# Delta heads of a hybrid block: the 16-row diagonal blocks of a triangular inverse, solved on VectorE instead of built up on TensorE

## The edit

The 16-row diagonal blocks of the inverse are now solved on VectorE by forward substitution, for all blocks of all four chunks at once: two blocks lie side by side in the 32 columns of a tile, a transpose brings the entries of L to where they are multiplied, and each of 15 rows takes one multiply and one sum. The result is written as XT; TensorE transposes it once, ScalarE copies that to X, and the block levels 3, 4 and 5 of the loop (sizes 16, 32, 64) stay on TensorE, all in j = 2. The decay terms of a head move from its j = 0 to the end of the unit before, the output of a head moves one unit later, and the turns are spread otherwise over the units.

```diff
+SOLVED = 16
+FIRST_LEVEL = 3
+UPDATES = LEVELS - 1 - FIRST_LEVEL
...
-            return range(*((0, 2), (2, 5), (5, 8), (8, 10))[j] if n == MANY else (2 * j, 2 * j + 2))
+            return range(*((0, 1), (1, 4), (4, 7), (7, 10))[j] if n == MANY else ((0, 1), (1, 3), (3, 5), (5, 8))[j])
...
-                if j == 0 and k == 12:
-                    pe.wait_ge(d_b0, h + 1)
+                if j == 1 and k == 6:
+                    pe.wait_ge(d_x, h * (UPDATES + 1) + 1)
+                    pe.wait_ge(d_kv, h + 1)
                     for c in range(4):
-                        mm = nc.tensor.transpose(bank4[3][:, c, :], cc(bt[0], c), ident)
-                    mm.then_inc(d_b0t, 1)
-                if j in (1, 2) and k in (0, 6, 11):
-                    lv = 3 * (j - 1) + (0, 6, 11).index(k)
-                    pe.wait_ge(d_x, h * LEVELS + lv + 1)
-                    pe.wait_ge(d_bt, h * (LEVELS - 1) + lv + 1)
+                        mm = nc.tensor.transpose(bank4[5][:, c, :], cc(XT, c), ident)
+                    mm.then_inc(d_xt, 1)
+                if j == 2 and k in (1, 6, 11):
+                    lv = FIRST_LEVEL + (1, 6, 11).index(k)
...
-                    if 0 < lv < LEVELS - 1:
+                    if lv > FIRST_LEVEL:
                         for c in range(4):
                             mm = nc.tensor.transpose(bank4[6][:, c, :], cc(X, c), ident)
                     mm.then_inc(d_t1, 1)
-                if j in (1, 2) and k in (2, 8, 13):
-                    lv = 3 * (j - 1) + (2, 8, 13).index(k)
+                if j == 2 and k in (3, 8, 13):
+                    lv = FIRST_LEVEL + (3, 8, 13).index(k)
...
+            def copy_inverse(h):
+
+                act.wait_ge(d_xt, h + 1)
+                nc.scalar.activation(X[:, :], bank[5][:, :], ACT.Copy).then_inc(d_xc, 1)
...
+            def decay_factors(h):
+
+                dve.wait_ge(d_egc, h + 1)
+                step(v.scalar_tensor_tensor(nbeg[:, :], bcol[:, :], -1.0, egc[:, :], ALU.mult, ALU.mult))
+                dve.wait_ge(d_dec, h + 1)
+                v.tensor_tensor(bt[0][:, :], dec[:, :], BB[:, :], ALU.mult).then_inc(d_bb, 1)
+
+            def solve_blocks(h):
+
+                dve.wait_ge(d_p1, h * 4 + 1)
+                dve.wait_ge(d_bb, h + 1)
+                step(v.tensor_tensor(bank[4][:, :], bank[4][:, :], bt[0][:, :], ALU.mult))
+                step.sync()
+                step(v.tensor_tensor(r4(bt[1]), bank4[4], b4(minus[:, :]), ALU.mult))
+                step(v.tensor_copy(solved[:, :, :], one32[:, :].unsqueeze(1).to_broadcast([P, 4, 32])))
+                step.sync()
+                step(v.tensor_reduce(packed_l[:, :, :], bt[1][:, :].rearrange("p (c g s) -> p c s g", c=4, s=SOLVED),
+                                     AX.X, ALU.add))
+                step.sync()
+                step(v.tensor_tensor(packed_l[:, :, :], packed_l[:, :, :],
+                                     one16[:, :].unsqueeze(1).to_broadcast([P, 4, SOLVED]), ALU.add))
+                step.sync()
+                step(v.transpose(known[:, :, :], packed_l[:, :, :].rearrange("p c s -> p (c s)").unsqueeze(2)
+                                 .to_broadcast([P, 4 * SOLVED, 32])))
+                step.sync()
+                of_row = known[:, :, :].rearrange("p (c s) (g j) -> p c s g j", c=4, g=2)
+                x = solved[:, :, :].rearrange("p c (g s) -> p c g s", g=2)
+                for i in range(1, SOLVED):
+                    step(v.tensor_tensor(terms[:, :, :, 0:i + 1], of_row[:, :, i, :, 0:i + 1], x[:, :, :, 0:i + 1], ALU.mult))
+                    step.sync()
+                    step(v.tensor_reduce(x[:, :, :, i], terms[:, :, :, 0:i + 1], AX.X, ALU.add))
+                    step.sync()
+                v.tensor_tensor(XT[:, :].rearrange("p (c a n) -> p c a n", c=4, a=4),
+                                solved[:, :, :].unsqueeze(2).to_broadcast([P, 4, 4, 32]),
+                                inside[:, :].rearrange("p (a n) -> p a n", a=4).unsqueeze(1).to_broadcast([P, 4, 4, 32]),
+                                ALU.mult).then_inc(d_x, 1)
...
+            def later_levels(h, p):
+
+                dve.wait_ge(d_eg, h + 1)
+                v.tensor_tensor(qd[:, :], dq[p][:, :], eg[:, :], ALU.mult).then_inc(d_in, 1)
+                for lv in (FIRST_LEVEL, FIRST_LEVEL + 1):
+                    v.tensor_tensor(r4(bt[(lv + 1) % 2]), bank4[4], level(lv + 1), ALU.mult).then_inc(d_bt, 1)
...
                     if not first:
+                        if j == 0:
+                            solve_blocks(h - 1)
                         delta_part(h - 1, 1 - p, j, turns_between(units, j), next_turn)
-                        next_turn()
+                        if j:
+                            next_turn()
...
                         if not first:
+                            if j == 0:
+                                query_decays(h - 1)
                             ahead_of_unit(h - 1, j)
...
+                        if j == 0 and not first:
+                            if not (isinstance(h, int) and h == 1):
+                                output(h - 2, p)
+                            later_levels(h - 1, 1 - p)
                     else:
+                        decay_terms(h)
                         if not first:
                             next_turn()
...
-                            output(h - 1, 1 - p)
+                        decay_factors(h)
                     if first:
                         turn_unit(c + j)
-                    elif j < 2:
-                        next_turn()
-                    assert not queue
+                    else:
+                        while queue:
+                            next_turn()
```

More of the change, by code:

```diff
@@ L79 @@
 MANY, FEW = 5, 4
-MANY_HEADS = 10
-C_MANY = TURN_A + TURN_G + TURN_0
-C_FEW = C_MANY + MANY * MANY_HEADS
+MANY_PAIRS, FEW_PAIRS = 5, 2
+C_ONE = TURN_A + TURN_G + TURN_0
+C_MANY = C_ONE + FEW
+C_FEW = C_MANY + 2 * MANY * MANY_PAIRS
 DBUF = 3
@@ L229, in hybrid_block @@
         dq, dk, dv, dz = zip(*[[dn(f"{x}{p}") for x in "qkvz"] for p in range(2)])
-        (cv, th, dsq, drs, BG, BB, eg, dec, qks, bt0, bt1, X, XT, T1, kdec, vb, qd) = [
-            dn(x) for x in ("cv", "th", "sq", "rs", "BG", "BB", "eg", "dec", "qks", "bt0", "bt1",
-                            "X", "XT", "T1", "kdec", "vb", "qd")]
-        bt = [bt0, bt1]
+        cv, th, dsq, drs, BG, BB, eg = [dn(x) for x in ("cv", "th", "sq", "rs", "BG", "BB", "eg")]
+        at_known = spots[0]
+        bt1, X, T1 = [dn(x) for x in ("bt1", "X", "T1")]
+        spots.pop(0)
+        XT, qks, bt0, kdec, vb, qd = [dn(x) for x in ("XT", "qks", "bt0", "kdec", "vb", "qd")]
+        dec = place("dn_dec", [P, T], F32, r1 + 2 * T * 4)
+        bt = [bt0, bt1]
+        known = place("dn_known", [P, 4 * SOLVED, 32], F32, at_known)
+        solved = place("dn_solved", [P, 4, 32], F32, r1 + 3 * T * 4)
+        terms = place("dn_terms", [P, 4, 2, SOLVED], F32, r1 + 3 * T * 4 + 512)
+        packed_l = place("dn_packed", [P, 4, SOLVED], F32, r1 + 3 * T * 4 + 1024)
+        one16 = place("dn_one16", [P, SOLVED], F32, r1 + 3 * T * 4 + 1280)
+        one32 = place("dn_one32", [P, 32], F32, r1 + 3 * T * 4 + 1344)
+        minus = place("dn_minus", [P, P], F32, r1 + 3 * T * 4 + 1472)
+        inside = place("dn_inside", [P, P], F32, offset["acst"] + 4 * T * 4)
         small = spots.pop(0)
@@ L330, in hybrid_block @@
         (d_th, d_cv, d_nrm, d_bc, d_dd, d_kc, d_eg, d_dec, d_egc, d_p1, d_bt, d_x, d_kv,
-         d_in, d_t1, d_t1c, d_xx, d_ks, d_r, d_v, d_vc, d_st, d_s, d_o, d_done, d_b0, d_b0t) = (
+         d_in, d_t1, d_t1c, d_xx, d_ks, d_r, d_v, d_vc, d_st, d_s, d_o, d_done, d_bb, d_xt, d_xc) = (
             sem("d_" + n) for n in (
                 "th", "cv", "nrm", "bc", "dd", "kc", "eg", "dec", "egc", "p1", "bt", "x",
-                "kv", "in", "t1", "t1c", "xx", "ks", "r", "v", "vc", "st", "s", "o", "done", "b0", "b0t"))
+                "kv", "in", "t1", "t1c", "xx", "ks", "r", "v", "vc", "st", "s", "o", "done", "bb", "xt", "xc"))
         s_oh, s_ol, s_back, s_mrg, s_mh, s_ml, s_x2, s_x2d = (
@@ L453, in copied @@
         def copied(h, lv):
-            return h * (2 * LEVELS - 3) + 2 * lv + 1
+            return h * (2 * UPDATES - 1) + 2 * (lv - FIRST_LEVEL) + 1
         def packed(b, c, lv):
@@ L561, in _, with head @@
                         half_turned(u - 2, f)
-            def head(h, c, n):
+            def head(h, c, n, s=None):
                 for j in range(4):
@@ L568, in head @@
                         half_turned(c + m // 2 if isinstance(c, int) else (c[0], c[1], c[2] + m // 2), m % 2)
-                sp.wait_ge(d_done, h + ONE)
-                if isinstance(h, int):
-                    sp.dma_start(y_d[:, h - 1, :], yrow[(h - 1) % 2][:, :]).then_inc(s_kept, 16)
+                    if j == 1 and s is not None:
+                        sp.wait_ge(d_done, h - 1 + ONE)
```

(123 more changed lines are left out.)

8 lines of the change are left out of this document (7 added, 1 removed).

## What the kernel has to compute

```python
decay = jnp.where(i >= j, jnp.exp(jnp.where(i >= j, diff, 0.0)), 0.0)
kb = kc * bc[..., None]
lmat = jnp.where(i > j, jnp.einsum('nbhid,nbhjd->nbhij', kb, kc) * decay, 0.0)
rhs = jnp.concatenate([vc * bc[..., None], kb * jnp.exp(gam)[..., None]], axis=-1)
sol = lax.linalg.triangular_solve(lmat, rhs, left_side=True, lower=True, unit_diagonal=True)
```

## Where the time went without the edit

| | before |
|---|---|
| Device time, median of 3 | 4830.37 us |
| Profiled execution, first to last instruction (its span) | 4826.9 us |
| TensorE busy | 4642.5 us, 96% |
| VectorE busy | 2780.6 us, 58% |
| ScalarE busy | 1655.7 us, 34% |
| GpSimd busy | 2414.5 us, 50% |
| Turn of a half row unit on VectorE, 128x1024 | x256, mean 1227 ns |
| Chain that ended last, by engine | TensorE 53%, issue 35%, GpSimd 8% |

### Profiler output for the unedited kernel

How to read it: one execution, slowest core, us unless ns; L and a number is a source line. 1 busy time by engine, 2 the same in 40 slices (tenths; PEclk the granted TensorE clock), 3 DMA queues, 4 the chain that set the end, 5 groups by cost and what they waited for, 6 DMA issues and landing times.

```text
span 4826.9 us, 66035 instructions
## 1 busy us (share of the span) xinstructions
PE 4642.5 (96%) x24602; PEld 4186.0 (87%) x24602; DVE 2780.6 (58%) x4289; ACT 1655.7 (34%) x2209; POOL 2414.5 (50%) x1220
## 2 busy tenths in 40 slices
PE   3899999999999999999989999999999999999998
PEld 2788887788888888878859999999999999999997
DVE  7343422555555554254555688777772666666664
ACT  2322221444444444222233333322323333333333
POOL 2333333322232222333434688877775767767663
PEclk7999999999999999999999999999999999999999
DMA  9487778878777666567645566599996888888883
GB/s 368 159 269 251 252 237 286 286 252 257 250 249 251 221 221 200 210 246 242 258 153 196 185 200 207 177 325 356 355 354 239 292 307 323 302 315 311 308 322 124
DMA packets 370464, 1244.73 MB, mean 258 GB/s; under 512 B 47712, under 2 KB 113376, under 8 KB 313088
## 3 DMA queue, kind: packets, MB, share of 16 engines
q1 hardware_dynamic: 242576, 834.77, 51.2%
q0 software_dynamic: 49152, 268.67, 14.8%
q10 hardware_dynamic: 78576, 139.36, 8.3%
HBM read 1039.48 MB, written 201.59 MB: 257 GB/s over the span
## 4 chain that ended last, share of the span: by engine, by line
PE 53%; issue 35%; POOL 8%; DMA 1%; DVE 1%; ACT 1%; POOLq 0%; ACTq 0%; SPq 0%; DVEq 0%
PE bank L1047 7%; PE bank L1051 7%; PE bank L1049 7%; PE bank L1134 7%; PE bank L1136 7%; PE bank L1135 7%; POOL lo L641 7%; PE bank L730 3%; PE bank L732 3%; PE bank L734 3%; POOL lo L651 1%; PE bank L744 1%; POOL G_d L689 1%; DMA half<-ada_late 0%; DMA cf<-act_d 0%
## 5 line engine op out<-in xcount | busy, mean ns | idle before, releaser
L641 POOL TENSOR_TENSOR lo<-raw,hi 128x2048 fp32r<-128x2048 f32 x168 | 772.4, 4598 | 1632.6 <-ACT hi L1193 1632.6
L651 POOL TENSOR_TENSOR lo<-raw,hi 128x1024 fp32r<-128x1024 f32 x376 | 905.0, 2415 | 453.2 <-ACT hi L1510 449.4
L730 PE MATMUL bank<-xh,hi 128*128 128x512 f32 x2336 | 980.1, 420 | 17.4 <-POOL lo L641 9.7
L734 PE MATMUL bank<-xh,lo 128*128 128x512 f32 x2336 | 918.0, 393 | 0.0
L732 PE MATMUL bank<-xl,hi 128*128 128x512 f32 x2336 | 915.6, 392 | 0.0
L1510 ACT ACTIVATE hi<-raw 128x1024 fp32r<-128x1024 f32 x528 | 546.9, 1057 | 928.2 <-PE bank L1051 764.8
L1047 PE MATMUL bank<-xh,hi 128*128 128x384 f32 (+1 forms) x2176 | 740.9, 341 | 18.1 <-DVE xl L1788 8.8
L1051 PE MATMUL bank<-xh,lo 128*128 128x384 f32 (+1 forms) x2176 | 737.0, 339 | 0.0
L1049 PE MATMUL bank<-xl,hi 128*128 128x384 f32 (+1 forms) x2176 | 736.8, 339 | 0.0
L1134 PE MATMUL bank<-CH,hi 128*128 128x384 f32 x2048 | 692.6, 338 | 4.7 <-POOL lo L651 3.8
L1136 PE MATMUL bank<-CH,lo 128*128 128x384 f32 x2048 | 686.9, 335 | 0.0
(11 more groups left out here) (319 smaller groups left out, 6499.7 us busy)
## 6 DMA issues: line engine op xcount, KB each, us to landing
raw<-stream SPq DMA_DIRECT2D x528, 512.0 KB, 5.9
raw<-stream SPq DMA_DIRECT2D x168, 1024.0 KB, 6.9
turn_in<-stream SPq DMA_DIRECT2D x256, 512.0 KB, 5.8
rows_d<-turn_out SPq DMA_DIRECT2D x512, 256.0 KB, 5.5
half<-ada_late SPq DMA_DIRECT2D x128, 512.0 KB, 4.6
arow<-stream SPq DMA_DIRECT2D x32, 1024.0 KB, 5.8
G_d<-dn_zero ACTq DMA_DIRECT2D x16, 1536.0 KB, 6.7
act_d<-etile ACTq DMA_DIRECT2D x128, 192.0 KB
```

Of the source, the lines that this page charges most:

```text
L641: nc.gpsimd.tensor_tensor(lo[s][:, :], raw[s][:, :], hi[s][:, :].bitcast(F32), ALU.subtract).then_inc(raw_used[s], 1)
L651: nc.gpsimd.tensor_tensor(lo_h[slot], raw_h[h % 4], hi_h[slot].bitcast(F32), ALU.subtract).then_inc(f_lo[h % 4], 1)
L730: nc.tensor.matmul(out, hi[slot][:, w], at_k(x[0], k), start=(k == 0), stop=False, skip_group_check=True)
L734: mm = nc.tensor.matmul(out, lo[slot][:, w], at_k(x[0], k), start=False, stop=(k == KT - 1), skip_group_check=True)
```

## Forecast, written ahead of the run

TensorE was taken to bound the delta heads, busy 67.5 of 68 us per head. About 7 us removed per head, less 3 to 5 us of new waits, left 16 x 3.3 = 53 us: 4777 us, range 4722 to 4835.

## Timing with the edit

Run time went up by 2.8%.

The time went up: 4962.8 us, median of four runs (4958.55 to 4973.32), against 4829.7 us before (4828.34 to 4831.9); ratio 1.0278, 95% interval 1.0264 to 1.0293. The change costs 133 us; a gain of about 53 us was forecast.

The account below looks back on a forecast made before the run.

Parts of the forecast that it names:

- The work taken off TensorE: Delta heads: three of six levels and three of five transpose groups removed per head, 6.7 us, about 7 with a bubble.
- The 30 short operations: Solve on VectorE: 15 steps, each a multiply and a sum, 8.3 us for 30 at about 0.28 us with the semaphore.
- the estimate of 0.23 us: One multiply or sum of the solve on VectorE, at the mean size of 72 elements, estimated from measured rows.
- The 0.05 us that the forecast added for each semaphore: Solve on VectorE: each short operation raised from 0.23 us to about 0.28 us.
- The solve would end 19 us into the head: VectorE's chain of about 14.5 us starts late, ends some 19 us in; TensorE asks about 17.5 us in.
- 3 to 5 us of new waits per head: TensorE in the delta heads, from the late solve and queries' norm matmul; leaves about 3 of the 7 us.
- The way to the other side: Each of 30 short instructions costs 0.45 us, chain grows 5 us, waits outgrow 7 us, about 4860 us; slower 0.11.

## Looking back

### Why the prediction was wrong

The forecast was 4777 us, and the changed kernel took 4962.8. **The main cause is contention between VectorE and GpSimd.** In each head GpSimd forms the low halves of the next weight tiles by a subtraction over SBUF tiles that takes 4.6 us. The change put two kinds of VectorE operations with both operands in SBUF into the time of such a subtraction, and each of them stood still until it ended: the product of four elements for nbeg (decay factors of the scan) took 3.57 us in every head instead of 0.16, and one multiply of the solve 4.2 to 4.6 us instead of 0.2 in fifteen of the sixteen heads. TensorE therefore waited 125 us for the solve. With GpSimd's subtraction cut to a sixteenth of its columns, and VectorE's instructions as they were, the kernel took 4851.6 us, 111 us less, and the wait for the solve was 11.3 us.

The Trainium skill, page "SBUF — State Buffer", section "Who interferes with whom", says that a VectorE instruction with two SBUF inputs contends with a GpSimd instruction that reads SBUF, and that the loser blocks fully instead of slowing down. The trace agrees: the long multiply ended at 1449.32 us, GpSimd's subtraction at 1449.24.

Point by point:

- **The work taken off TensorE would be worth 7 us per head, 112 us in all: right.** With GpSimd's subtraction short, 14 of the 15 steps left out and one turn moved, so that TensorE had next to no waits, the kernel took 4721.4 us, 112 us less than before, and a head 60.6 us instead of 67.6.
- **The 30 short operations would take 8.3 us: right for themselves.** Without GpSimd's interference multiply and sum take 237 and 230 ns on average, as the estimate of 0.23 us had it; from 1442.36 to 1454.34 us of the trace the 30 took 12.0 us, of which 4.0 were the one delay. The 0.05 us that the forecast added for each semaphore stood in none of its rows; some 0.03 us pass between two operations.
- **The solve would end 19 us into the head, 1.5 us after TensorE asks for it: this is the step that failed.** It took each operation at the length that its size asks for, wherever it stood. The change had moved the product for nbeg, and the decay product behind it, into one of GpSimd's subtractions, and the solve across the next. In the head looked at TensorE asked 18.9 us after its first product and the result came at 26.7; the two delays are 7.4 us of that. With the short subtraction it asked at 18.9 as well and the result came at 19.2, so that the sizes of the chain were right and the contention was what was missing.
- **3 to 5 us of new waits per head: measured 11.8** (188 us of waits of TensorE over the stage, by 16). With the subtraction short and one turn moved, the waits for the solve and for the squares of the queries were 45 us, 2.8 per head. So the waits that come from the chain's own length were sized about rightly; those of contention and of the turns were missing.
- **Waits for the data of turns were left out of the sum.** Ten heads have three turns in unit j = 2, as before, but closer together: VectorE came to the third 3.7 us after the start of the first instead of 6.8. There are two input buffers, and the third turn stood about 6 us for its data, with the state copy that TensorE needs behind it in VectorE's list: 59 us of waits. With the short subtraction, moving one of the three into a pause of the scan removed these waits and took the time from 4851.6 to 4777.1 us.
- **TensorE's clock was left out too.** After the idle 7.8 us the granted clock was 0.50 for about 5 us, with a matmul every 0.43 us instead of 0.23; from 953 to 1900 us it was 0.91 on average, before the change 1.00. A head of 76.02 us, less the 60.58 of its work and 11.76 of waits, leaves 3.68 us, some 59 us in all. An estimate from the two rates comes near: sixteen stretches of 5 us behind the waits for the solve and ten of 4 us behind those for the state copy (1494.2 to 1498.2 us in the head looked at) lose some 56 us.
- **The way to the other side was named with the wrong cause.** It put the loss into a cost of each of the 30 instructions (0.45 us, 4860 us). All but one kept their 0.23; one of them, and one instruction ahead of the chain, took 3.6 to 4.6 us.

The account: 188 us of waits and an estimated 56 us of lowered clock, less 112 us of work, make 132 us; 133 were measured. By runs, taking the causes away one after the other, it is 111 us for the short subtraction (4962.8 to 4851.6), 74 for the moved turn (to 4777.1) and 56 for leaving out 14 steps (to 4721.4). In another order the parts would be cut differently, since waits hide behind one another.

That it is the operands' place, and not GpSimd's work as such, was shown without leaving work out: with the solve's operand in PSUM (the accumulation banks) and the two SBUF products of the decay factors avoided or moved, the kernel took 4875.4 us, its multiplies taking 0.23 us on average with GpSimd subtracting beside them, and with one more operation moved out of the way 4855.1 us, close to the 4851.6 of the short subtraction. Even without the contention the change as it stands is no gain; with the short subtraction it became one only together with the other spread of the turns. That spread with all the work done was not run, so whether the change can be made to pay is open.

The kernel before had the decay product, two SBUF tiles of 512 elements, and the product for nbeg in each head too. They took 0.68 and 0.16 us every time: VectorE came to them only after waiting for ScalarE, in the head looked at 3.6 us after GpSimd had ended. The change put them 1.05 us behind the start of GpSimd's instruction; the trace of before already showed when GpSimd is at work.

### What to carry to other kernels

Before moving VectorE work in time, lay GpSimd's timeline beside the new place and sort the moved operations by where their operands lie: an operation that reads two SBUF tiles can cost the rest of a GpSimd instruction (here a subtraction over SBUF tiles) however small it is, and the profile books that as busy time of VectorE; a mean far above what the size asks for, or a maximum of 4 us beside a median of 0.24, gives it away. A chain of small operations that must meet a deadline on the bounding engine needs slack for that, or one operand in PSUM. And where loads have two buffers, count how many consumers stand in a row without a pause before respreading them.

### What the runs showed of the hardware

- An operation with a single SBUF operand can stand still as well: the scaling of 12 float32 weights, SBUF to SBUF, took 1.2 to 1.5 us in the 13 heads in which GpSimd's subtraction was under way, with the solve's operand in PSUM, and 0.13 us once it was moved to where GpSimd was idle. The same section of the Trainium skill's page "SBUF — State Buffer" says that copies and operations with a scalar can enter modes that use both of VectorE's SBUF ports, and contend then; the trace agrees that it contends, with an end at 1485.49 us against GpSimd's 1485.46; which mode it was in, no run shows. The sums over the same tiles never stood still (288 ns at most in 240).
- The delay lasts to the end of the GpSimd instruction, to within 0.1 us in all 31 cases of the changed kernel, whatever the size of the VectorE operation (four elements: 3.57 us).
